# Expert weights of a diffusion backbone: two issuing queues in place of one

## The chip, the cores and the metric

The kernel runs on one core of one Trainium2 chip. Its time is the device time of one execution in microseconds (us). Of the kernel before three executions were timed; one more was taken by the hardware profiler, and all rows of the trace come from that one.

## What is computed

A backbone of two layers over 256 context and 256 latent tokens of width 1024. Layer 0 mixes tokens by gated linear attention and has a dense feed-forward part; layer 1 mixes by RWKV-7 and ends in a mixture of 8 experts, of which each latent token takes 2. The change lies in the mixture alone:

```python
def moe_ffn(h, router, w_gu, w_d):
    logits = (h @ router).astype(jnp.float32)
    top_logits, top_idx = lax.top_k(logits, TOP_K)
    weights = jax.nn.softmax(top_logits, axis=-1)
    combine = jnp.sum(jax.nn.one_hot(top_idx, N_EXPERTS, dtype=jnp.float32) * weights[..., None], axis=-2)
    out = jnp.zeros(h.shape, jnp.float32)
    for e in range(N_EXPERTS):
        out = out + combine[..., e:e + 1] * swiglu(h, w_gu[e], w_d[e])
    return out.astype(h.dtype)
```

`swiglu` is `(silu(a) * b) @ w_d` with `a, b` the halves of `h @ w_gu[e]`. All is float32: `w_gu[e]` is 1024 x 7168, `w_d[e]` 3584 x 1024, 44 MB an expert.

## The kernel before

The 256 latent tokens are routed, and each expert works on the tokens gathered for it, in a fixed number of slots: 64 at most places of the order of work, 112 at places 1 and 3 (CAPS). The expert at place 0 is always expert 0; which expert stands at a later place is read from `EXPERT`, which the vector engine (DVE) writes before it raises `S["route"]`. Experts whose tokens overflow their slots get further turns (`second_items`), which these inputs use only if there are any.

**Weights and rings.** The gate/up weights of an expert come in 32 units (`GU_UNITS`) of 256 rows by 896 columns, laid as 128 partitions x 2 rows of 3584 B, into a ring of 8 slots (`GU_RING`, `gu_slots`). The down weights come in 14 units (`WD_UNITS`) of 256 rows by 1024 columns (rows of 4096 B) into a ring of 7 slots (`WD_RING`, `wd_slots`). PE, the tensor engine, raises `gu_used` and `wd_used` as it finishes a unit, and each slot has a semaphore of its own for arrival (`gu_in`, `wd_in`).

**PE's order in one expert** (`item`, from L1197 on in `@block.tensor`). There are 4 groups g of 8 gate/up units: four for the gate half, four for the up half. Between the halves of group g stand the down units of group g - 1 (`down_units`, L1224), 3 for g = 1, 4 for g = 2, 3 for g = 3, and the last four (10 to 13) come after group 3. Gate/up products are L1186 at places of 64 slots (`turned_products`) and L1243 at places of 112; L1209 gathers the tokens of the next expert, L1197 turns the hidden values back, L1179 scatters the outputs of the expert before. The module-level list `NEED` writes this order out.

**SyncE's order** (`@block.sync`, L486 to L529). SP, the sync engine, first fills both rings (8 gate/up units, then 7 down units, all of expert 0). Then it walks `NEED` once for each expert, and for each unit there it fetches the one that will take the same slot: a gate/up unit 8 further on, or a down unit 7 further on, where need be of the next expert. Each fetch waits for its slot and then issues (L495 for gate/up, L502 for down):

```python
for kind, u in NEED:
    ahead, units = ring_size[kind]
    if u + ahead < units:
        fetch[kind](e, n, [u + ahead])
    elif n + 1 < NE:
        if later is None:
            if n == 0:
                sp.wait_ge(S["route"], 1)
            later = number(n + 1)
        fetch[kind](later, n + 1, [u + ahead - units])
```

So all expert weights go through one queue, in the order in which PE gives slots back.

**GpSimd** (POOL, `@block.gpsimd`) makes masks and constants, and issues some small loads of its own before the mixture: the low-rank weights of RWKV (L616), `rw_g1` (L620), `rw_g2` (L630, L631) and the router's (L637). Its last work before is the constants at L638 to L650; then its program ends.

Of the kernel before, what the change touches and what calls it, by code (L numbers as in the profile page):

```python
# [13 lines left out]
P = 128  # L14
D = 1024
KT = D // P
SEG = 256
# [31 lines left out]
NE, FE = 8, 3584  # L49
# [9 lines left out]
def most_overflow():  # L59

    most = 0
    for parts in itertools.product(range(PARTS), repeat=NE):
# [12 lines left out]
GCOLS = 896  # L75
# [3 lines left out]
GU_UNITS, GU_RING, GU_SLOT = 2 * GROUPS * 4, 8, 2 * GCOLS  # L79
WD_UNITS, WD_RING, WD_SLOT = FE // SEG, 7, 2 * D  # L80
GROUP_DOWN = [[u for u in range(WD_UNITS) if (2 * u + 1) // GT_N == g] for g in range(GROUPS)]
NEED = [unit for g in range(GROUPS)
        for unit in [("gu", 8 * g + kp) for kp in range(4)] + [("wd", u) for u in (GROUP_DOWN[g - 1] if g else [])]
        + [("gu", 8 * g + 4 + kp) for kp in range(4)]] + [("wd", u) for u in GROUP_DOWN[GROUPS - 1]]
# [4 lines left out]
def hybrid_backbone(nc, A, out):  # L89

    ctx = ExitStack()
    with ctx:
# [3 lines left out]
        def sem(name):  # L96
            return ctx.enter_context(nc.semaphore(name))
# [148 lines left out]
        EXPERT = masks2[:, 48:48 + MORE_PARTS].bitcast(mybir.dt.int32)  # L246
# [6 lines left out]
        gu_slots = [ring_arena[:, GU_SLOT * i:GU_SLOT * i + GU_SLOT] for i in range(GU_RING)]  # L253
        wd_slots = [arena[:, 17664 + WD_SLOT * i:17664 + WD_SLOT * i + WD_SLOT] for i in range(WD_RING)]
# [48 lines left out]
        def second_items(eng, item):  # L303

            eng.wait_ge(S["route"], 1)
            with eng.Fori(0, MORE_ITEMS) as x:
                over = eng.value_load(more_i[0:1, bass.ds(x, 1)], min_val=0, max_val=1)
                with eng.If(over > 0):
                    item(eng.value_load(more_i[0:1, bass.ds(x + MORE_ITEMS, 1)], min_val=0, max_val=MORE_PARTS - 1), x + NE)
            return eng.value_load(more_i[0:1, 2 * MORE_ITEMS:2 * MORE_ITEMS + 1], min_val=NE, max_val=NE + MORE_ITEMS)  # L310
# [48 lines left out]
        gu_in = [sem(f"gu_in{i}") for i in range(GU_RING)]  # L359
        wd_in = [sem(f"wd_in{i}") for i in range(WD_RING)]  # L360
# [94 lines left out]
        @block.sync  # L455
        def _(sp):
            for n, name in enumerate(("ctx", "x")):
                sp.dma_start(x_tm[:, 2 * n:2 * n + 2, :],
                             A[name][0].rearrange("(t p) d -> p t d", p=P)).then_inc(S["x_in"], 16)
            for n, pack in enumerate(PACKS):  # L460
                row = 0
                for name, rows in pack:
                    v = A[name]
                    while len(v.shape) > 2:
                        v = v.rearrange("a b ... -> (a b) ...")
                    if len(v.shape) == 2:
                        v = v.rearrange("a b -> (a b)")
                    sp.dma_start(packs[row:row + rows, n, :], v.rearrange("(r c) -> r c", c=P)).then_inc(S["vec_in"], 16)
                    row += rows
            for cid, src in enumerate(chunks):  # L470
                if cid >= RING:
                    sp.wait_ge(*frees[cid - RING])
                for lat, name in enumerate(("rw_k1", "rw_o")):
                    if cid == first[name]:
                        for d in range(2):
                            sp.wait_ge(dv_s[d], DVS.before(lat, SC))
                kk, cc = src.shape[1], src.shape[2]
                dst = ring[:, (cid % RING) * SLOT:(cid % RING) * SLOT + kk * cc].rearrange("p (k n) -> p k n", k=kk)
                sp.dma_start(dst, src).then_inc(w_in[cid % RING], 16)
                if cid == RING - 1:  # L480
                    sp.wait_ge(S["vec_out"], 3)
                    sp.wait_ge(S["x_t_out"], KT)
                    sp.wait_ge(S["zeroed"], 1)
                    for d in range(2):
                        sp.dma_start(W2[16 * d:16 * d + 16, d, :], A["gla_w_g2"][0, d]).then_inc(S["small_in"], 16)
            gu, wd = A["moe_w_gu"][0], A["moe_w_d"][0]  # L486

            def gate_up(e, n, units):

                for u in units:  # L490
                    g, half, kp = u // 8, u // 4 % 2, u % 4
                    col = half * FE + GCOLS * g
                    src = gu[e, 256 * kp:256 * kp + 256, col:col + GCOLS].rearrange("(k p) n -> p k n", p=P)
                    sp.wait_ge(S["gu_used"], GU_UNITS * n + u + 1)
                    sp.dma_start(gu_slots[u % GU_RING].rearrange("p (k n) -> p k n", k=2), src).then_inc(gu_in[u % GU_RING], 16)  # L495

            def down(e, n, units):

                for u in units:
                    src = wd[e, SEG * u:SEG * u + SEG, :].rearrange("(k p) n -> p k n", p=P)  # L500
                    sp.wait_ge(S["wd_used"], WD_UNITS * n + u + 1)
                    sp.dma_start(wd_slots[u % WD_RING].rearrange("p (k n) -> p k n", k=2), src).then_inc(wd_in[u % WD_RING], 16)  # L502

            def number(n):
                return sp.value_load(EXPERT[0:1, bass.ds(n, 1)], min_val=0, max_val=NE - 1)
            gate_up(0, 0, range(GU_RING))
            down(0, 0, range(WD_RING))
            fetch = {"gu": gate_up, "wd": down}
            ring_size = {"gu": (GU_RING, GU_UNITS), "wd": (WD_RING, WD_UNITS)}
            e = 0  # L510
            for n in range(NE):
                later = None
                for kind, u in NEED:
                    ahead, units = ring_size[kind]
                    if u + ahead < units:
                        fetch[kind](e, n, [u + ahead])
                    elif n + 1 < NE:
                        if later is None:
                            if n == 0:
                                sp.wait_ge(S["route"], 1)  # L520
                            later = number(n + 1)
                        fetch[kind](later, n + 1, [u + ahead - units])
                e = later

            def more(x, n):
                e = sp.value_load(EXPERT[0:1, bass.ds(x, 1)], min_val=0, max_val=NE - 1)
                for kind, u in NEED:
                    fetch[kind](e, n, [u])
            second_items(sp, more)  # L529
            for q in range(4):  # L530
                t, h = q // 2, q % 2
                sp.wait_ge(S["out_c"], q + 1)
                sp.dma_start(out[0, P * t:P * t + P, 512 * h:512 * h + 512],
                             OT[:, t, 512 * h:512 * h + 512]).then_inc(S["stored"], 16)
            sp.wait_ge(S["stored"], 64)
# [3 lines left out]
        def _(pool):  # L539
            g = nc.gpsimd  # L540
            n = [0]
# [81 lines left out]
            for r in range(2):  # L623
                half = HEAD_SUM[CH * r:CH * r + CH, :, :]
# [23 lines left out]
            for e in range(NE):  # L648
                g.memset(PLACE_ROW[:, e:e + 1], float(PLACES[e]))
                ins = g.memset(CAP_ROW[:, e:e + 1], float(CAPS[e]))  # L650
            ins.then_inc(S["consts"], 1)


        @block.tensor
        def _(pe):
# [14 lines left out]
            for n, pack in enumerate(PACKS):  # L670
                rows = sum(r for _, r in pack)
                T.transpose(ps[6][:, n * P:n * P + rows], packs[0:rows, n, :], ident[0:rows, 0:rows]).then_inc(S["vec_t"], 1)
# [950 lines left out]
        def _(dve):  # L1623
# [79 lines left out]
            for n in range(3):  # L1703
                rows = sum(r for _, r in PACKS[n])
                dve.wait_ge(S["vec_t"], 3)
                Vv.tensor_copy(vecs[:, n * P:n * P + rows], ps[6][:, n * P:n * P + rows]).then_inc(S["vec_out"], 1)
# [583 lines left out]
```

## Time and profile before

| what | value |
|---|---|
| median of 3 executions | 2482.05 us (2477.44 to 2489.22) |
| profiled execution: its time | 2484.62 us |
| profiled execution: its span | 2482.9 us |
| PE busy | 2273.2 us (92%) |
| DVE, ACT, POOL busy | 657.2, 454.6, 48.6 us |
| DMA moved, in all | 502.60 MB, mean 202 GB/s |
| of it by the hardware queue q1 | 180148 packets, 494.27 MB |
| of it by the software queue q0 | 1616 packets, 5.54 MB |
| gate/up fetches | 256 of 896 KB, 15.9 us from issue to landing (median) |
| down fetches | 112 of 1024 KB, 17.1 us |

Times are counted from the start of the span. PE is the tensor engine, PEld its weight loads, SPq the sync engine's queue of instructions. A line such as "L1186 PE MATMUL" is a line of the kernel's source. The column of the granted clock (PEclk) is a share of TensorE's full 2.4 GHz; 0.5 is 1.2 GHz. The page cuts the span into 40 slices of 62 us; in its GB/s row the slices of the mixture, from the 26th on, read 335 407 363 309 384 406 357 299 403 407 407 407 407 407 177, with one slice or two of lower value for each place of 112 slots.

### The profile page before, as it was taken

Reading aid. Unit: us, or ns where it says so; the run is one execution under the profiler, and the core shown is the slowest. Engines: PE = TensorE matmul, PEld = TensorE weight load, DVE = VectorE, ACT = ScalarE, POOL = GpSimd, SP = SyncE. Lnnn points to the kernel's source line nnn. Section 1 sums busy time; section 2 is a strip of 40 time slices with the busy share of each in tenths; the row PEclk is TensorE's granted clock in tenths of the full one; section 3 lists DMA queues with packets and bytes.
Section 4 is the critical chain, followed back from the end, with each engine's and each line's share of the span. In section 5 each row is a group of like instructions: output and inputs, shape, how many; then the busy total and the mean of one; then the engine's idle time right before and its main releaser. Section 6 shows DMA issues by size and latency. Waiting matters only on the chain.

```text
span 2482.9 us, 43079 instructions
## 1 busy us (share of the span) xinstructions
PE 2273.2 (92%) x19363; PEld 1418.4 (57%) x19364; DVE 657.2 (26%) x1175; ACT 454.6 (18%) x771; POOL 48.6 (2%) x165
## 2 busy tenths in 40 slices
PE   6999869899999999897997997999999999898986
PEld 3474644344446877787877876457736763333332
DVE  1032460400000035777467753100010001000102
ACT  3134011200000116454423433000000000000001
POOL 0000000400000000000000000000000000000000
PEclk8999889999999999999999998999999999898988
DMA  7254101622223462102340026899899989999994
GB/s 259 85 187 164 56 1 51 197 92 68 85 68 119 145 234 96 35 4 86 114 153 4 4 81 237 335 407 363 309 384 406 357 299 403 407 407 407 407 407 177
DMA packets 181950, 502.60 MB, mean 202 GB/s; under 512 B 9570, under 2 KB 73380, under 8 KB 175620
## 3 DMA queue, kind: packets, MB, share of 16 engines
q1 hardware_dynamic: 180148, 494.27, 53.4%
q0 software_dynamic: 1616, 5.54, 0.7%
q8 instruction: 155, 2.54, 0.4%
q14 instruction: 31, 0.25, 0.0%
HBM read 498.72 MB, written 1.05 MB: 201 GB/s over the span
## 4 chain that ended last, share of the span: by engine, by line
PE 39%; SPq 6%; DMA 5%; DVE 4%; issue 2%; ACT 1%; DVEq 0%; ACTq 0%
PE banks L1224 7%; PE banks L968 7%; PE banks L1186 7%; PE banks L1243 7%; DMA ring_arena<-in_moe_w_gu 5%; SPq L495 4%; SPq L502 3%; PE banks L735 3%; PE banks L1197 1%; PE banks L1120 1%; PE banks L1209 1%; PE banks L1179 1%; DVE ring_arena L1987 1%; PE banks L915 1%; PE banks L928 1%
## 5 line engine op out<-in xcount | busy, mean ns | idle before, releaser
L1186 PE MATMUL banks<-ring_arena 128*64 128x448 f32 x1536 | 321.9, 569 | 46.1 <-DMA ring_arena<-in_moe_w_gu 46.1
L735 PE MATMUL banks<-ring_arena 128*128 128x256 f32 (+1 forms) x1024 | 314.9, 466 | 15.4 <-DVE ring_arena L1793 9.2
L872 PE MATMUL banks<-ring_arena 128*128 128x512 f32 x704 | 305.4, 597 | 6.4 <-ACT ring_arena L1308 6.1
L735 PEld LDWEIGHTS banks<-ring_arena 128*128 128x128 f32 x1024 | 195.5, 192 | 134.2 <-issue 101.8
L1224 PE MATMUL banks<-ring_arena 128*64 128x512 f32 (+1 forms) x896 | 254.5, 613 | 7.0 <-DVE ring_arena L2204 7.0
L1186 PEld LDWEIGHTS banks<-ring_arena 128*64 128x64 f32 x1536 | 110.7, 143 | 238.3 <-issue 219.1
L968 PE MATMUL banks<-ring_arena 64*64 64x128 f32 (+1 forms) x6144 | 203.5, 256 | 36.9 <-DVE ring_arena L1992 19.5
L872 PEld LDWEIGHTS banks<-ring_arena 128*128 128x128 f32 x704 | 134.7, 192 | 176.3 <-issue 175.2
L968 PEld LDWEIGHTS banks<-ring_arena 64*64 64x64 f32 x6144 | 190.8, 135 | 44.0 <-issue 29.7
L1224 PEld LDWEIGHTS banks<-ring_arena 128*64 128x64 f32 (+1 forms) x896 | 91.3, 151 | 155.2 <-issue 154.1
L1243 PEld LDWEIGHTS banks<-ring_arena 128*64 128x64 f32 x3584 | 171.8, 137 | 9.4 <-issue 9.2
L1243 PE MATMUL banks<-ring_arena 128*64 128x112 f32 x3584 | 174.8, 259 | 0.0
L885 PE MATMUL banks<-ring_arena 128*128 128x256 f32 x704 | 157.4, 380 | 0.9 <-DVE ring_arena L1808 0.9
L885 PEld LDWEIGHTS banks<-ring_arena 128*128 128x128 f32 x704 | 133.0, 190 | 26.1 <-issue 6.7
L2212 DVE TENSOR_TENSOR ring_arena<-ring_arena,banks 128x448 f32<-128x448 f32 x24 | 14.9, 621 | 457.4 <-PE banks L1186 457.4
L1333 ACT ACTIVATE ring_arena<-banks 128x256 f32<-128x256 f32 (+2 forms) x94 | 40.2, 441 | 293.4 <-PE banks L735 178.4
L1494 ACT COPY ring_arena<-banks 128x1024 f32<-128x1024 f32 (+1 forms) x80 | 72.4, 929 | 110.8 <-DVE ring_arena L1987 97.7
L1595 ACT ACTIVATE ring_arena<-banks 128x448 f32<-128x448 f32 x24 | 13.1, 545 | 397.0 <-PE banks L1186 397.0
L1808 DVE TENSOR_TENSOR ring_arena<-ring_arena,banks 128x512 f32<-128x512 f32 x22 | 15.1, 688 | 260.3 <-PE banks L872 260.3
L2217 DVE TENSOR_TENSOR ring_arena<-ring_arena,banks 128x448 f32<-128x448 f32 (+1 forms) x16 | 8.3, 560 | 263.6 <-PE banks L1243 263.6
L1634 DVE RECIPROCAL rstd<-std 128x512 f32<-128x512 f32 (+1 forms) x11 | 30.5, 2771 | 145.3 <-ACT std L1292 136.1
L1403 ACT ACTIVATE ring_arena<-banks 128x512 f32<-128x512 f32 x22 | 13.1, 597 | 272.2 <-PE banks L872 272.2
(340 smaller groups left out, 2008.3 us busy)
## 6 DMA issues: line engine op xcount, KB each, us to landing
ring_arena<-in_moe_w_gu SPq DMA_DIRECT2D x256, 896.0 KB, 15.9
ring_arena<-in_moe_w_d SPq DMA_DIRECT2D x112, 1024.0 KB, 17.1
ring_arena<-in_mod_w SPq DMA_DIRECT2D x48, 1024.0 KB, 6.7
ring_arena<-in_ff_w_gu SPq DMA_DIRECT2D x22, 1024.0 KB, 5.1
ring_arena<-in_ff_w_d SPq DMA_DIRECT2D x22, 1024.0 KB, 4.9
ring_arena<-in_rw_w_rkv SPq DMA_DIRECT2D x20, 1024.0 KB, 5.4
ring_arena<-in_gla_w_in SPq DMA_DIRECT2D x12, 1024.0 KB, 5.5
ring_arena<-in_gla_w_out SPq DMA_DIRECT2D x4, 1024.0 KB, 6.6
```

Source lines behind the costliest of these rows:

```text
L495: sp.dma_start(gu_slots[u % GU_RING].rearrange("p (k n) -> p k n", k=2), src).then_inc(gu_in[u % GU_RING], 16)
L502: sp.dma_start(wd_slots[u % WD_RING].rearrange("p (k n) -> p k n", k=2), src).then_inc(wd_in[u % WD_RING], 16)
L735: ins = T.matmul(b[:, 0:width], w[:, k, j * P:j * P + P], src[:, k, :], start=(k == 0), stop=(k == KT - 1))
L872: ins = T.matmul(ps[4 * (p % 2) + 2 * ab + j][:, :], w[:, k, j * P:j * P + P], H2[:, k, :], start=(k == 0), stop=(k == KT - 1))
L885: ins = T.matmul(ps[4 * half + j // 2][:, cols], w[:, k, j * P:j * P + P], HID[:, 2 * i + k, tok_cols(half)], start=(i == 0 and k == 0 and ...
L968: ins = T.matmul(bank[rows[1 - r if cross and p >= HP // 2 else r], p, 0:x.shape[-1]], lhs[rows[r], p, :], x, start=first and p % (HP // 2 ...
L1186: ins = T.matmul(ps[2 * half][slots_at(h, CH), 0:BLOCK], XG[:, 2 * kp + kk, 0:CH], w[:, kk, BLOCK * h:BLOCK * h + BLOCK], start=(kp == 0 a ...
L1224: ins = T.matmul(ps[6 + h][slots_at(h, cap), :], HX[:, 2 * u + k, 0:cap], w[:, k, 512 * h:512 * h + 512], start=(u == 0 and k == 0), stop= ...
L1243: ins = T.matmul(bank[CH * h:CH * h + CH, (c % 4) * CAP:(c % 4) * CAP + cap], w[:, kk, c * P + CH * h:c * P + CH * h + CH], XG[:, 2 * kp + ...
L1333: C.activation(dst, src, func, **kw).then_inc(S["pj_out"], 1)
L1494: C.copy(w[d]["ZT"][:, :, half], scan_banks(d, 0)[:, :, half]).then_inc(za_s[d], 1)
L1634: link(Vv.reciprocal(rstd[:, 0:width], std[:, 0:width]))
```

## The change

The down fetches go from SP to GpSimd. SP now issues only gate/up units, in plain order, and each waits for its slot in that ring; GpSimd issues only down units, after its constants (L650), and each waits for its slot in the down ring. `NEED` is no longer read. Both engines wait for `S["route"]` once, read the expert's number for themselves, and both run `second_items`. What is fetched, the slots and PE's program stay as they are.

```diff
-            gate_up(0, 0, range(GU_RING))
-            down(0, 0, range(WD_RING))
-            fetch = {"gu": gate_up, "wd": down}
-            ring_size = {"gu": (GU_RING, GU_UNITS), "wd": (WD_RING, WD_UNITS)}
-            e = 0
-            for n in range(NE):
-                later = None
-                for kind, u in NEED:
...
+            for u in range(GU_UNITS):
+                gate_up(0, 0, u)
+            sp.wait_ge(S["route"], 1)
+            for n in range(1, NE):
+                e = sp.value_load(EXPERT[0:1, bass.ds(n, 1)], min_val=0, max_val=NE - 1)
+                for u in range(GU_UNITS):
+                    gate_up(e, n, u)
...
+            wd = A["moe_w_d"][0]
+
+            def down(e, n, u):
+
+                src = wd[e, SEG * u:SEG * u + SEG, :].rearrange("(k p) n -> p k n", p=P)
+                pool.wait_ge(S["wd_used"], WD_UNITS * n + u + 1)
+                pool.dma_start(wd_slots[u % WD_RING].rearrange("p (k n) -> p k n", k=2), src).then_inc(wd_in[u % WD_RING], 16)
+            for u in range(WD_UNITS):
+                down(0, 0, u)
+            pool.wait_ge(S["route"], 1)
+            for n in range(1, NE):
+                e = pool.value_load(EXPERT[0:1, bass.ds(n, 1)], min_val=0, max_val=NE - 1)
+                for u in range(WD_UNITS):
+                    down(e, n, u)
...
+            second_items(pool, more_down)
```

## Rows read from the trace of the kernel before

**Rows 1.** The page's part 4: the chain that ended last, by engine.
```profile
PE 39%; SPq 6%; DMA 5%; DVE 4%; issue 2%; ACT 1%; DVEq 0%; ACTq 0%
```
**Rows 2.** PE's waits, 1540 to 2483 us: us in total, times, longest.
```profile
PE banks L1186 <- DMA ring_arena<-in_moe_w_gu: 46.1, 18, 7.6
```
**Rows 3.** Stretches of places 1 and 5: us, busy of each engine (x instructions), PEclk, DMA share, GB/s.
```profile
1710.00:1740.00 30.00, 30.00 (x347) 20.62 (x344) 1.66 (x3) 0.89 (x2) 0.00 (x0) 1.00 0.92 320
...
2137.00:2246.00 109.00, 96.33 (x493) 39.93 (x489) 9.99 (x28) 5.52 (x11) 0.00 (x0) 0.94 1.03 407
```
**Rows 4.** SP's queue in order of time, expert 0: start, us, units issued.
```profile
1560.17 20.08 SPq L495 DMA_DIRECT2D ring_arena<-in_moe_w_gu  x12
1581.60 3.80 SPq L502 DMA_DIRECT2D ring_arena<-in_moe_w_d  x3
1586.54 16.79 SPq L495 DMA_DIRECT2D ring_arena<-in_moe_w_gu  x8
1603.37 7.84 SPq L502 DMA_DIRECT2D ring_arena<-in_moe_w_d  x4
```
**Rows 5.** PE in order of time, expert 0: start, us, x8 instructions a unit.
```profile
1579.67 5.32 PE L1224 MATMUL banks<-ring_arena 128*64 128x512 f32 x24
...
1600.03 7.04 PE L1224 MATMUL banks<-ring_arena 128*64 128x512 f32 x32
...
1617.54 4.73 PE L1186 MATMUL banks<-ring_arena 128*64 128x448 f32 x24
...
1630.91 6.42 PE L1186 MATMUL banks<-ring_arena 128*64 128x448 f32 x24 [3.50 <-DMA ring_arena<-in_moe_w_gu]
```
**Rows 6.** The chain in order of time: unit 31 of places 0 and 7.
```profile
1620.25 17.30 DMA ring_arena<-in_moe_w_gu
1637.60 1.72 PE banks L1186 x8
...
2430.54 18.00 DMA ring_arena<-in_moe_w_gu
```
**Rows 7.** Queues in 1459 to 1461 us: packets, MB, share; then stretches as in rows 3.
```profile
q0 software_dynamic: 168, 0.60, 79.0%
q1 hardware_dynamic: 196, 0.20, 29.5%
...
1458.00:1460.00 2.00, 2.00 (x11) 1.77 (x10) 1.78 (x6) 0.00 (x0) 0.00 (x0) 1.00 1.07 389
...
1462.00:1466.00 4.00, 4.00 (x18) 1.71 (x18) 0.08 (x1) 3.93 (x10) 0.00 (x0) 1.00 1.10 347
```
**Rows 8.** POOL in order of time; last, the only weight-loading queue in 1455 to 1458.
```profile
1454.59 0.58 POOL L630 DMA_DIRECT2D ring_arena<-in_rw_g  x1 [259.98 <-DVE x_stream L2058]
...
1529.74 0.09 POOL L650 MEMSET ring_arena<- 128x1 f32 x1
...
q1 hardware_dynamic: 840, 0.86, 88.2%
```
**Rows 9.** PE in order of time, end of place 4 and start of place 5.
```profile
2039.44 3.68 PE L1209 MATMUL banks<-ring_arena 128*128 128x64 f32 x32
...
2122.18 1.72 PE L1186 MATMUL banks<-ring_arena 128*64 128x448 f32 x8 [0.29 <-DMA ring_arena<-in_moe_w_gu]
...
2137.74 3.79 PE L1209 MATMUL banks<-ring_arena 128*128 128x64 f32 x32
...
2160.70 3.25 PE L1186 MATMUL banks<-ring_arena 128*64 128x448 f32 x8 [5.95 <-DMA ring_arena<-in_moe_w_gu]
```
**Rows 10.** SP's queue in order of time, at the start and at place 4.
```profile
1512.90 5.94 SPq L495 DMA_DIRECT2D ring_arena<-in_moe_w_gu  x8
1525.77 10.46 SPq L502 DMA_DIRECT2D ring_arena<-in_moe_w_d  x7
...
2044.95 20.09 SPq L495 DMA_DIRECT2D ring_arena<-in_moe_w_gu  x12
```
**Rows 11.** A stretch as in rows 3, behind the stall of expert 0.
```profile
1631.00:1637.00 6.00, 6.00 (x24) 2.28 (x24) 0.00 (x0) 0.00 (x0) 0.00 (x0) 0.72 1.03 406
```

More of the change, by code:

```diff
@@ L485, in _ @@
                         sp.dma_start(W2[16 * d:16 * d + 16, d, :], A["gla_w_g2"][0, d]).then_inc(S["small_in"], 16)
[L486 to L505, printed above, removed]
-            gate_up(0, 0, range(GU_RING))
@@ L507, in _ @@
-            down(0, 0, range(WD_RING))
-            fetch = {"gu": gate_up, "wd": down}
-            ring_size = {"gu": (GU_RING, GU_UNITS), "wd": (WD_RING, WD_UNITS)}
-            e = 0
-            for n in range(NE):
-                later = None
-                for kind, u in NEED:
[L514 to L523, printed above, removed]
+            gu = A["moe_w_gu"][0]
@@ new lines, in gate_up @@
+            def gate_up(e, n, u):
+                g, half, kp = u // 8, u // 4 % 2, u % 4
+                col = half * FE + GCOLS * g
+                src = gu[e, 256 * kp:256 * kp + 256, col:col + GCOLS].rearrange("(k p) n -> p k n", p=P)
+                sp.wait_ge(S["gu_used"], GU_UNITS * n + u + 1)
+                sp.dma_start(gu_slots[u % GU_RING].rearrange("p (k n) -> p k n", k=2), src).then_inc(gu_in[u % GU_RING], 16)
+            for u in range(GU_UNITS):
+                gate_up(0, 0, u)
@@ L525, in more @@
+            sp.wait_ge(S["route"], 1)
[3 more added lines that the diff above has]
+                    gate_up(e, n, u)
             def more(x, n):
                 e = sp.value_load(EXPERT[0:1, bass.ds(x, 1)], min_val=0, max_val=NE - 1)
-                for kind, u in NEED:
-                    fetch[kind](e, n, [u])
+                for u in range(GU_UNITS):
+                    gate_up(e, n, u)
@@ L651, in _, with more_down @@
             ins.then_inc(S["consts"], 1)
+            wd = A["moe_w_d"][0]
[10 more added lines that the diff above has]
+                    down(e, n, u)
+            def more_down(x, n):
+                e = pool.value_load(EXPERT[0:1, bass.ds(x, 1)], min_val=0, max_val=NE - 1)
+                for u in range(WD_UNITS):
+                    down(e, n, u)
+            second_items(pool, more_down)
         @block.tensor
```

## The prediction

> **What bounds the kernel now.** I read the chain first [rows 1]: PE holds 39% of the span, SP's queue 6% and DMA 5%, and that DMA share is all gate/up weights. The change touches only how expert weights are fetched, so I went to the stretch where experts run, 1550 to 2465 us. Of PE's waits there, 46.1 us are for gate/up weights; none is for down weights [rows 2]. The table by stage shows why [rows 3]. The experts with 64 slots (places 0, 2, 4 to 7) run with the DMA engines full, at 407 GB/s at place 5; those with 112 (places 1 and 3) are PE's, and DMA falls to 320 GB/s because both rings are full. A light expert needs 32 gate/up units of 917,504 B and 14 down units of 1,048,576 B; at 407 GB/s these take 2.254 and 2.576 us, so an expert takes 72.1 + 36.1 = 108.2 us. PE alone needs about 98 us: from 2039.4 to 2137.7 with its stalls at place 4 it is 98.3 [rows 9]. So places 5 to 7 go at the pace of bytes, and places 0 and 2 start with full rings and overdraw them near their end.
>
> **How the order of bytes sets the stall.** In expert 0 SP issues 12 gate/up units (8 to 19), 3 down (7 to 9), 8 gate/up (20 to 27), 4 down (10 to 13), then 28 to 31 [rows 4]. This is the order in which PE gives slots back: SP's one queue is seldom held by a wrong slot, so little head-of-line blocking is there to remove. PE's wait for unit 28 ends at 1630.91 [rows 5]. It stands behind 20 gate/up and 7 down units and itself: 21 x 2.254 + 7 x 2.576 = 65.4 us. A landing clock with its zero at 1630.9 - 65.4 = 1565.5 must put unit 31 at 1565.5 + 24 x 2.254 + 18.0 = 1637.6; the chain has 1620.25 + 17.30 = 1637.55 [rows 6]. The model holds, and I use it for the rest. By it, unit 27 lands before at 1565.5 + 20 x 2.254 + 7.7 = 1618.3, ahead of PE's need at about 1620.7 (1617.54 plus two units of 1.55 after unit 25 [rows 5]): no stall. One stall of 3.5 us at unit 28 and one of 0.26 follow.
>
> **Part 1, down weights on their own queue.** What do two queues do to each other? The nearest row is 1459 to 1461 us, where GpSimd's load of rw_g2 (rows of 4096 B) meets SP's rw_w_o (rows of 1024 B): 168 packets of the one, 196 of the other [rows 7]. That is packet for packet, not in order of issue: SP's queue had been moving data alone for 3 us before [rows 8]. Down and gate/up rows are 4096 and 3584 B, 256 of each in a unit, so while both queues hold work the units go in pairs of 2.254 + 2.576 = 4.83 us. The Trainium skill (DMA: Bandwidth & Descriptors, "Queues, rings and completion order") says each engine takes turns between queue rows by whole packet; the trace agrees, at 168 to 196.
>
> Now expert 0 after. Down units 10 to 13 have slots from 1600.03 + 7.04/4 = 1601.8 on [rows 5]; by the landing clock gate/up 22 or 23 is then on its way, and in the order before they would have waited for unit 27. GpSimd issues a load of 512 KB in 0.58 us [rows 8], so one of 1024 KB in some 1.2 (an estimate), and its first data come late: issued 1454.59, none until 1458 [rows 8]. So they start sharing at 1602 to 1606 and need four pairs, 19.3 us. By the landing clock units 24 to 27, wanted from about 1614 on, come about 4.8 us apart instead of 2.25, and unit 27 lands only when all seven down units are through: 1565.5 + 20 x 2.254 + 18.0 = 1628.6. This holds for any share that serves down first, so it is the worst case of displacement too. Then PE does unit 27 (1.55), down(2) (5.32 as issued [rows 5], 0.17 of it beside the next) and units 28 to 31 (6.2, all landed by 1637.6, as the next expert's down units, freed only from 1632, come too late): 1628.6 + 1.55 + 5.15 + 6.2 = 1641.5. Before, unit 31 began at 1637.60 [rows 6], so ended at 1639.25. So **+2.2 us**, though the stalls themselves grow from 3.8 to about 8 us.
>
> The same order, load and stall (3.8 us) are at place 2: **+2.2**. PE's experts 1 and 3 pass it on whole, since they end with both rings full. At place 4 it is swallowed: place 5 waits 5.95 us at its unit 8 for bytes [rows 9]. From 2044.95, when units 8 to 19 of place 4 are issued [rows 10], DMA doesn't rest. Bytes from there: 24 x 2.254 + 7 x 2.576 + 3 x 108.2 = 396.7 us. They are the same bytes after, and with 8 gate/up slots outstanding (18 us of DMA) and the 4 down slots freed meanwhile (10 us), against PE's longest stretch without giving back a gate/up slot, from 2123.8 to about 2143 (2137.74 + 3.79 + 1.5) [rows 9], DMA has no cause to idle. Last, the tail. Unit 31 of place 7 lands at 2430.54 + 18.00 = 2448.5 [rows 6] in either kernel. But unit 27 now lands just four units earlier, 2448.5 - 9.0 = 2439.5, with down(2) and four units of PE behind it: 2439.5 + 12.9 = 2452.4 against 2448.5 + 1.7 = 2450.2. **+2.2**. Sum: 6.6 us.
>
> **The clock.** After the 3.5 us stall the granted clock is 0.72 over the 6 us from 1631 [rows 11]: 0.28 x 6 x 2 = 3.4 us of them at 1.2 GHz. That was free, as units came at DMA's pace. After, such a piece may fall on down(2), which is on the path: at most 3.4/2 = 1.7 us, at least 0. Three places; I take half, **+2.5**.
>
> **Part 2, SP without down weights.** SP issues 32 instead of 46 per expert. In full stages its issues take about 2 us each, which is the queue pushing back at DMA's pace and not SP's own cost: with the queue empty, 8 units are issued in 5.94 us [rows 10]. So 0. Nothing else is queued behind SP but the stores.
>
> **Part 3, GpSimd.** Its last older work ends at 1529.8 [rows 8], so the first 7 down units start some 4 us after SP's 1525.77 [rows 10]. The cover: SP's last of them goes out by 1536.2 and the next fetch not before 1560.17 [rows 4, 10], and PE wants the first down unit at 1579.67 [rows 5]. Cost 0; without the cover it would be 4 us, to which the added first-data latency of 4 comes. Issues: 14 of some 1.2 us per expert, beside 98 us. Its waits on slots and on `route` hold up only down fetches, and no later engine waits for GpSimd. A down slot is refilled half an expert ahead, 49 us, so a few us of latency are hidden; below that cover PE would stall on L1224.
>
> **Part 4, the shared rate.** Does a mix move 407 GB/s? In 1459 to 1461 it is 0.80 MB in 2 us, 400, where the packets alone (1024 B at 347 [rows 7], 4096 B taken at 407) would give 393: +2%. The window 1458 to 1460 gives 389 [rows 7]. Pairs at 414 take 4.75 us, at 389 they take 5.05. Shared pairs on the path: 7 + 3 x 14 = 49 from place 4 on, 7 each in places 0 and 2: 63. Hence -5 to +14 us; I take 0, since the two-us row lies nearest to it.
>
> **Sum:** 6.6 + 2.5 = +9 us. The profiled execution took 2484.62 (span 2482.9), 2.6 above the median 2482.05. It becomes 2493.7; on the median's footing **2491 us**, +0.37%. I call within 0.5% (12.4 us: 2469.6 to 2494.5) no change, which is about what a measurement of this kernel can tell.
>
> **Rivals.**
> A. *No displacement* (0.18): GpSimd's late data and SP's head start keep the old order where it matters. For it: first data 3.5 us or more after issue. Against: packet for packet in rows 7. Then 0 us: 2482. The Trainium skill (same page, "Issuing engines are not separate DMA queues") says that a second issuer only saves issue time; priced by that alone the time would be 2482 too.
> B. *The mix is slower* (0.22), the one that ends clearly slower: while both queues hold work the engines move 389 instead of 407. 63 pairs x 0.22 = 14 us on top of 9: 2505. It decides from about 3.5 us more than my sum, pairs of 4.89 (402 GB/s). For it: 389 and its neighbour, 400. Against: both are short, beside 1 KB rows. The Trainium skill (same page, "Latency and other measured facts") suspects that software rings slow two of 16 engines; no row shows it.
> C. *The mix is faster* (0.10): at 414, 5 us back: 2486. To come out over 0.5% faster, pairs must drop to 4.83 - 21.5/63 = 4.49 us, 438 GB/s; no row of two us shows it.
> D. My forecast (0.50), own range 2484 to 2497 (no clock loss and +2% of the pairs, up to all three dips and some noise).
>
> **Chances.** Faster 0.04 (the end of C). Slower: B 0.21, and 0.14 of D above 2494.5: 0.35. Same 0.61. The range goes from just under A, 2477, to just over B, 2508.
>
> **What the profile after would show.** Down issues on GpSimd's queue, x112, and a software queue of some 117 MB. In expert 0, several stalls of 1 to 3 us on L1186 between 1614 and 1630 in place of one of 3.5 at 1627.4; gate/up waits of PE over 50 us where before 46.1; the place 0 end some 2 to 4 us later, the same at place 2; 407 GB/s in places 5 to 7; last gate/up landing 4 to 6 us later. Wrong, if L1224 waits for down weights, if places 5 to 7 take other than 108 to 109 us each (rate), or if place 0 ends when it did (A).

## The result, and the profile after

The changed kernel takes 2491.15 us (median of 20, 2485.98 to 2498.9) against 2482.27 of the kernel before (median of 20, 2474.49 to 2491.23): ratio 1.0033, 95% interval 1.0022 to 1.0044. A second series gave 1.0044 (1.0028 to 1.0059). So it is slower, by 9 to 12 us, as forecast in sign. Both ratios are under the 0.5% up to which the forecast speaks of no change; the second one's interval reaches over it.

The page of the changed kernel, its queues and its two kinds of expert fetch (packets, MB, share of the 16 engines; then count, KB, us from issue to landing):

```profile
span 2486.2 us, 43149 instructions
...
q1 hardware_dynamic: 149684, 376.82, 41.1%
q0 software_dynamic: 32080, 122.99, 13.0%
...
ring_arena<-in_moe_w_gu SPq DMA_DIRECT2D x256, 896.0 KB, 16.5
ring_arena<-in_moe_w_d POOLq DMA_DIRECT2D x112, 1024.0 KB, 12.9
```

Down units land sooner (12.9 us, 17.1 before), gate/up units later (16.5, before 15.9). That is the change in two lines: the down units, fetched half an expert ahead (7 of 14), gained speed at the cost of the gate/up units, fetched a quarter ahead (8 of 32). The changed kernel's source lines stand one lower: L1186 of before is L1185 here, L1224 is L1223.

The stretches of place 5 on and of place 1 that answer to [rows 3]:

```profile
2145.00:2250.00 105.00, 95.90 (x472) 39.02 (x472) 9.99 (x28) 4.45 (x9) 9.05 (x13) 0.92 1.03 407
...
1710.00:1740.00 30.00, 30.00 (x388) 22.14 (x385) 1.66 (x3) 0.89 (x2) 1.95 (x3) 1.00 0.91 322
```

407 and 322 GB/s, before 407 and 320: the mix moves bytes as fast as one queue did. GpSimd's issues in expert 0, down units 7 to 9 and then 10 to 13 (start, us, and the idle time ahead with its releaser):

```profile
1585.72 0.71 POOL L637 DMA_DIRECT2D ring_arena<-in_moe_w_d  x1 [47.07 <-PE banks L1223]
...
1606.25 0.71 POOL L637 DMA_DIRECT2D ring_arena<-in_moe_w_d  x1 [16.38 <-PE banks L1223]
1607.97 0.72 POOL L637 DMA_DIRECT2D ring_arena<-in_moe_w_d  x1 [1.00 <-PE banks L1223]
```

Each goes out as its slot comes free. Unit 10, issued from 1606.25, has no data before 1610: in 1606 to 1610 us only q1 moves packets, so the first data come some 4 us after the issue. From then on the two queues share. In 1618 to 1622 us (queue: packets, MB, share):

```profile
q0 software_dynamic: 225, 0.86, 53.6%
q1 hardware_dynamic: 228, 0.77, 48.8%
```

One packet of a down unit goes for one of a gate/up unit (by the MB 210 rows of 4096 B and 215 of 3584 B; some packets carry no rows), though SP had issued its own up to unit 27 at 1605.82, ahead of down unit 10. What that does to gate/up is in the chain in order of time, to be read against [rows 6], and in PE's instructions in order of time, against [rows 5]:

```profile
1605.82 26.66 DMA ring_arena<-in_moe_w_gu
1632.52 1.72 PE banks L1185 x8
```

```profile
1620.69 2.18 PE L1185 MATMUL banks<-ring_arena 128*64 128x448 f32 x8 [2.11 <-DMA ring_arena<-in_moe_w_gu]
1622.80 3.15 PE L1196 MATMUL banks<-ident,ring_arena 64*128 64x64 f32 x16
1625.88 3.08 PE L1185 MATMUL banks<-ring_arena 128*64 128x448 f32 x8
1630.22 1.72 PE L1185 MATMUL banks<-ring_arena 128*64 128x448 f32 x8 [1.27 <-DMA ring_arena<-in_moe_w_gu]
1632.52 1.72 PE L1185 MATMUL banks<-ring_arena 128*64 128x448 f32 x8 [0.57 <-DMA ring_arena<-in_moe_w_gu]
1634.08 5.32 PE L1223 MATMUL banks<-ring_arena 128*64 128x512 f32 x24
1639.23 6.18 PE L1185 MATMUL banks<-ring_arena 128*64 128x448 f32 x32
```

Unit 27 takes 26.66 us from issue to landing, where units of the kernel before took 17 to 18 [rows 6]. This execution reached the first gather of the mixture at 1553.78 us, 3.9 later than the one before (1549.91), so times must be taken from the gather. Unit 27 lands 1632.5 - 1553.8 = 78.7 us after it. The forecast's landing clock had 1628.6 - 1549.9 = 78.7. Before down(2), the down units 7 to 9 (L1223 x24), there is now a row of short waits; units 28 to 31 behind it are all there.

### The profile page after: what moved, and what is told of

Read it like the earlier page. It is cut to its first block, busy times and chain, and to the rows that moved or that the text cites. A ratio compares the mean times of both kernels' runs of the same rounds, so it can differ in the third digit from the quotient of the medians.

```text
span 2486.2 us, 43149 instructions
## 1 busy us (share of the span) xinstructions
PE 2277.2 (92%) x19363; PEld 1417.1 (57%) x19364; DVE 656.8 (26%) x1175; ACT 454.2 (18%) x771; POOL 128.4 (5%) x278
## 4 chain that ended last, share of the span: by engine, by line
PE 40%; DMA 10%; DVE 4%; issue 2%; ACT 1%; SPq 0%; DVEq 0%; ACTq 0%
DMA ring_arena<-in_moe_w_gu 10%; PE banks L1223 8%; PE banks L1185 7%; PE banks L1242 7%; PE banks L967 7%; PE banks L734 3%; PE banks L1208 1%; PE banks L1119 1%; PE banks L1196 1%; PE banks L1178 1%; DVE ring_arena L1986 1%; PE banks L914 1%; DVE ring_arena L1991 1%; PE banks L927 1%; ACT ring_arena L1493 0%
## 5 line engine op out<-in xcount | busy, mean ns | idle before, releaser
L1185 PE MATMUL banks<-ring_arena 128*64 128x448 f32 x1536 | 326.5, 573 | 44.5 <-DMA ring_arena<-in_moe_w_gu 44.4
L1223 PE MATMUL banks<-ring_arena 128*64 128x512 f32 (+1 forms) x896 | 252.0, 606 | 7.0 <-DVE ring_arena L2203 7.0
L1185 PEld LDWEIGHTS banks<-ring_arena 128*64 128x64 f32 x1536 | 108.9, 142 | 241.8 <-issue 181.8
L1223 PEld LDWEIGHTS banks<-ring_arena 128*64 128x64 f32 (+1 forms) x896 | 91.0, 150 | 154.9 <-issue 153.9
L637 POOL DMA_DIRECT2D ring_arena<-in_moe_w_d x112 | 79.9, 714 | 810.6 <-PE banks L1223 805.1
## 6 DMA issues: line engine op xcount, KB each, us to landing
ring_arena<-in_moe_w_gu SPq DMA_DIRECT2D x256, 896.0 KB, 16.5
ring_arena<-in_moe_w_d POOLq DMA_DIRECT2D x112, 1024.0 KB, 12.9
```

The source lines that it names most:

```text
L637: pool.dma_start(wd_slots[u % WD_RING].rearrange("p (k n) -> p k n", k=2), src).then_inc(wd_in[u % WD_RING], 16)
L1185: ins = T.matmul(ps[2 * half][slots_at(h, CH), 0:BLOCK], XG[:, 2 * kp + kk, 0:CH], w[:, kk, BLOCK * h:BLOCK * h + BLOCK], start=(kp == 0 a ...
L1223: ins = T.matmul(ps[6 + h][slots_at(h, cap), :], HX[:, 2 * u + k, 0:cap], w[:, k, 512 * h:512 * h + 512], start=(u == 0 and k == 0), stop= ...
```

## Stages of several executions

One execution varies by several us ahead of the mixture, which no expert fetch touches but for the first units. So each kernel below was also read by its stages: the first gather's start, the time from there to the last gate/up product of place 7 split at the end of place 3, and the rest to the end of the span. The times of whole executions stand beside them.

| execution | its time | gather starts | places 0 to 3 | place 4 to last product | rest | mixture |
|---|---|---|---|---|---|---|
| before, first | 2484.62 | 1549.9 | 489.5 | 410.9 | 32.6 | 933.0 |
| before, second | 2488.71 | 1556.7 | 490.1 | 411.0 | 29.2 | 930.3 |
| before, third | 2488.91 | 1551.2 | 489.5 | 411.4 | 34.9 | 935.9 |
| after, first | 2487.79 | 1553.8 | 489.8 | 411.7 | 30.9 | 932.4 |
| after, second | 2487.2 | 1552.0 | 490.8 | 413.7 | 29.1 | 933.7 |
| after, third | 2490.4 | 1548.8 | 496.0 | 412.6 | 31.4 | 940.0 |
| after, fourth | 2496.08 | 1556.9 | 493.2 | 414.5 | 29.9 | 937.6 |

And the last gate/up product of a place, from that place's gather: place 0 before 89.4, 89.8, 89.9, after 91.6, 92.5, 91.1, 91.5; place 2 before 84.6, 84.8, 84.1, after 86.0, 86.2, 86.8, 86.8.

## The experiments

### The kernel before and the changed kernel, once more

No edit. Is the cost in the mixture at all?

> The kernel before, once more, for the spread of its stages from one execution to the next. The profiled executions of before and after differ by 3.3 us of span, of which 3.9 lie ahead of the mixture (its first gather starts at 1549.9 and 1553.8 us) and -0.5 in it; the medians differ by 8.9. Theory (displaced gate/up units cost in the mixture, TensorE's clock gives some back or not): the time ahead of the mixture varies by several us between executions of one kernel, so this run's first gather starts anywhere in 1548 to 1555. Rival (the cost lies ahead of the mixture, in what GpSimd's longer program does there): it starts at 1549 to 1551 again.

> The changed kernel, once more. Theory: the ratio is 1.003 again; the first gather starts anywhere in 1548 to 1555 us; in place 0 the last gate/up product ends 91 to 92 us after the first gather's start (89.3 before), place 0 as a whole is 0 to 2.5 us longer than before's 103.35. Rival (cost ahead of the mixture): first gather at 1553 to 1555 again, and mixture no longer than 933 us. Rival (slower software queue): places 5 to 7 take more than 109 us each at under 405 GB/s.

> The changed kernel once more, for its stages alone. Its 12 times in the second series lie in two heaps, 2482.7 to 2488.1 (4) and 2494.0 to 2499.3 (8), and the profiled ones so far, 2487.8 and 2487.2, are both of the lower one; their mixture took 932.4 and 933.7 us, against 933.0 and 930.3 in the kernel before. Theory: an execution of the upper heap has its 7 us in the mixture, by dips of the granted clock behind the many short waits; places 0 and 2 would be at 105.5 and 100.5 us or the end longer. Rival: it has them ahead of the mixture.

> The changed kernel, a fourth profile of its stages. In three, the mixture took 932.4, 933.7 and 940.0 us and started at 1553.8, 1552.0 and 1548.8. Theory (cost in the mixture, its size set by the dips of the clock): mixture at 932 to 941, with the last gate/up product of places 0 and 2 at 91 to 92.5 and 86 to 87 us after the gather. Rival (cost ahead of it): start at 1554 or later.

> The kernel before, a third profile of its stages. In two, the mixture took 933.0 and 930.3 us, started at 1549.9 and 1556.7, and had the last gate/up product of places 0 and 2 at 89.4 to 89.8 and 84.6 to 84.8. Theory: mixture at 928 to 934 and the same 89.4 to 89.8 and 84.6 to 84.8; so the upper values of the changed kernel don't occur here. Rival (the dips alone make 940 in either kernel): 936 or more.

The kernel before as a run of its own: 2483.02 us, ratio 1.0002 (0.9988 to 1.0015), so two series of the same kernel agree. The gather starts anywhere from 1549 to 1557 in both kernels, on average 1552.6 and 1552.9, so the profiles show no cost ahead of the mixture (with a spread of 8 us and seven profiles, 2 or 3 us there can't be excluded). In the mixture, the last gate/up products of places 0 and 2 are 2.0 us later each on average, with no overlap between the kernels. Places 0 to 3 together cost 2.7 us (489.7 to 492.5), the stretch from place 4 to the last product 2.0 (411.1 to 413.1). Against expectation the rest is 1.9 us shorter (32.2 to 30.3), and the third profile of before reached 935.9, above the 934 expected. Both come from one execution: in the third of before the span goes on for 17.8 us after PE's last instruction, in the six others for 12.0 to 12.8. Those 5 us lie behind the issue of the last store, where neither kernel differs; what they are wasn't found. Counted to PE's last instruction the mixture takes 918.9 us before and 923.6 after: 4.7 more.

The changed kernel's 12 times in the second series seemed to lie in two heaps, 2482.7 to 2488.1 and 2494.0 to 2499.3. The first series of 20 has no such gap. The one profile in the upper range, the fourth, has a late gather (1556.9) as well as a long mixture (937.6), and the longest mixture, the third's, came with the earliest gather (1548.8). So neither side of the question put to the third profile is borne out alone.

The clock shows in one group of instructions, down(3) of place 0, the last four down units. The changed kernel's second and third profile, each with the late gate/up units first and the 32 matmuls of down(3) last:

```profile
1624.92 3.25 PE L1185 MATMUL banks<-ring_arena 128*64 128x448 f32 x8 [3.10 <-DMA ring_arena<-in_moe_w_gu]
1628.97 3.25 PE L1185 MATMUL banks<-ring_arena 128*64 128x448 f32 x8 [0.79 <-DMA ring_arena<-in_moe_w_gu]
1632.01 6.40 PE L1223 MATMUL banks<-ring_arena 128*64 128x512 f32 x24
...
1649.66 7.09 PE L1223 MATMUL banks<-ring_arena 128*64 128x512 f32 x32 [1.17 <-DVE ring_arena L2203]
```

```profile
1618.94 1.72 PE L1185 MATMUL banks<-ring_arena 128*64 128x448 f32 x8 [1.18 <-DMA ring_arena<-in_moe_w_gu]
1623.76 5.04 PE L1185 MATMUL banks<-ring_arena 128*64 128x448 f32 x16 [3.09 <-DMA ring_arena<-in_moe_w_gu]
1628.63 5.32 PE L1223 MATMUL banks<-ring_arena 128*64 128x512 f32 x24
...
1645.19 10.05 PE L1223 MATMUL banks<-ring_arena 128*64 128x512 f32 x32 [1.17 <-DVE ring_arena L2203]
```

The same 32 matmuls take 7.09 us in the first of the two (and in the first profile) and 10.05 in the second (9.85 in the fourth profile); in all three profiles of the kernel before they took 8.78. In the first of the two the clock was down early, among units that came late anyway (8 matmuls in 3.25 us instead of 1.72), and was back for down(3). In the second less was lost early (16 matmuls in 5.04 us) and down(3) ran longest at the lower clock. Both show the landing distance of a pair: 1624.92 - 1620.09 = 4.83 us in the one (the unit before began at 1620.09), 1623.76 - 1618.94 = 4.82 in the other.

### The other order in one queue

```diff
+MIXED_NEED = []
+for _g in range(GROUPS):
+    _d = [("wd", u) for u in (GROUP_DOWN[_g - 1] if _g else [])]
+    _h = [("gu", 8 * _g + kp) for kp in range(4)]
+    for _i in range(4):
+        MIXED_NEED += _d[_i:_i + 1] + _h[_i:_i + 1]
+    MIXED_NEED += [("gu", 8 * _g + 4 + kp) for kp in range(4)]
+MIXED_NEED += [("wd", u) for u in GROUP_DOWN[GROUPS - 1]]
...
-                for kind, u in NEED:
+                for kind, u in (MIXED_NEED if CAPS[n] == CH else NEED):
```

> One queue on SyncE as before, but at the places of 64 slots the down fetches are issued alternately with the gate/up fetches ahead of which they come free, as two queues would move them. Theory (it is the order of the bytes, whoever issues them): place 0's last gate/up product ends 91 to 92 us after its first gather, as in the changed kernel, and the time is 2484 to 2494, ratio 1.001 to 1.005. Rivals (GpSimd or its software queue costs): no slower than the kernel before, ratio 0.999 to 1.001, and 89.3 us.

2502.44 us, ratio 1.0082 (1.0059 to 1.0105), last product of place 0 at 95.6 us. The sign is the theory's, the size is not: twice the changed kernel's loss, and above the range expected. SP's queue in order of time, and a stretch of the end of place 4 and of place 5:

```profile
1580.66 9.34 SPq L503 DMA_DIRECT2D ring_arena<-in_moe_w_gu  x6
1600.14 0.37 SPq L510 DMA_DIRECT2D ring_arena<-in_moe_w_d  x1
```

```profile
2140.00:2250.00 110.00, 97.03 (x478) 39.11 (x478) 10.38 (x31) 4.45 (x9) 0.00 (x0) 0.94 1.01 397
```

From 1590.0 to 1600.1 SP sits at a down slot that isn't free, with gate/up fetches behind it whose slots are. This is a head-of-line wait, which the kernel before seldom has [rows 4], and the DMA-bound stretch runs at 397 GB/s instead of 407; that the one causes the other is my reading, no run separates them. So the run shows that early down units in one queue do harm without any software queue, but it mixes two causes and doesn't measure the displacement by itself.

### All weights on the software queue, in the old order

The loop over `NEED` moved from SP to GpSimd as it stands, with the first 8 gate/up units issued ahead of the router's load:

```diff
+            gate_up(0, 0, range(GU_RING))
             pool.wait_ge(S["post_done"], 4 * KT)
             pool.dma_start(RT[:, :, :], A["moe_router"][0].rearrange("(k p) n -> p k n", p=P)).then_inc(S["rt_in"], 16)
...
+            down(0, 0, range(WD_RING))
...
+                for kind, u in NEED:
```

> All expert weights by GpSimd on the software queue, in the order of the kernel before: one queue again, but the other one. The router's load now stands behind the first 8 gate/up units, which may put the mixture's start 0 to 3 us later. Theory (what costs is the displaced order): in the mixture nothing changes against the kernel before, 930 to 933 us from the first gather to the end, last gate/up product of place 0 at 89.4 to 90 us, places 5 to 7 at 107 to 109 us and 407 GB/s; ratio 0.999 to 1.002. Rival (the software queue itself is slower, by descriptors or by latency): places 5 to 7 at over 110 us each or under 405 GB/s, ratio above 1.003.

2487.58 us, ratio 1.0013 (1.0001 to 1.0026), 3.4 us over before. In the one profile the mixture takes 930.3 us, as before, and the gather starts at 1556.8, late in the range of before; last product of place 0 at 89.2. Two stretches in the DMA-bound places:

```profile
2150.00:2250.00 100.00, 88.34 (x420) 34.61 (x418) 9.99 (x28) 2.54 (x5) 31.05 (x43) 0.90 1.02 407
2250.00:2350.00 100.00, 90.01 (x446) 36.77 (x444) 8.15 (x20) 4.45 (x9) 31.75 (x44) 0.91 1.02 407
```

407 GB/s with every expert byte on the software queue: its rate is not lower. But places 2 and 4 had their last products at 86.4 and 85.9, 1.9 and 1.6 us over the mean of before, which the theory didn't have. At place 2 the wait for unit 28 is 5.0 us (3.8 in the second profile of before), and the 32 matmuls behind it take 8.76 us, against 8.15. The 4 us to first data of a software fetch could do the first, but I didn't isolate it. This is as much as the changed kernel is late at place 2, so there the last product alone doesn't tell displacement from latency; and of the changed kernel's 9 us, up to these 3.4 could be the price of the software queue and not of the order (unless the router's load, which stands behind eight more issues here, has its part in them).

### Later down units: in one queue, and in two

Within a group the down fetches go out after the gate/up fetches of the second half:

```diff
+LATE = [unit for g in range(GROUPS)
+        for unit in [("gu", 8 * g + kp) for kp in range(8)] + [("wd", u) for u in (GROUP_DOWN[g - 1] if g else [])]]
+LATE += [("wd", u) for u in GROUP_DOWN[GROUPS - 1]]
...
-                for kind, u in NEED:
+                for kind, u in LATE:
```

> One queue on SyncE as before, but within a group the down fetches go out after the gate/up fetches of the second half, four units later. Theory: with gate/up units in front, unit 28 lands in place 0 at 10.3 us less on the landing clock, PE waits for none, and the last gate/up product ends 5.6 us earlier (84 us after the first gather in place of 89.3); the same at place 2; at place 7 the four last down units land after gate/up unit 31 and beside PE's own work, which takes 10 to 11 us off the end. Sum -20 us, 2462 (2456 to 2470). Rival (the order doesn't matter, or DMA idles because down fetches come late): 2478 to 2490, or PE waits for down weights on its L1224.

2473.21 us, ratio 0.9959 (0.9944 to 0.9974). Faster than both, by half of what I expected (9 us under before for 20). Last products at 83.6 and 78.7 (places 0 and 2), 0.1 and 0.3 us earlier than worked out (5.6 us before the 89.3 and 84.6 of the kernel before), and no wait for bytes there. But places 1 and 3 took 147.3 and 148.0 us instead of 143.9, with gate/up waits of 1.7 and 2.8: seven down units in a row now stood ahead of unit 8 of the next expert.

The same in two queues, on top of the changed kernel:

```diff
                 pool.wait_ge(S["wd_used"], WD_UNITS * n + u + 1)
+                if u >= WD_RING and isinstance(n, int):
+                    last = 23 if u < WD_RING + 3 else 31
+                    pool.wait_ge(gu_in[last % GU_RING], 16 * (last // GU_RING + 1) + 16 * (GU_UNITS // GU_RING) * n)
```

> The changed kernel, with one more wait: in each of the first 8 places GpSimd fetches down units 7 to 9 only when gate/up unit 23 has landed, and down units 10 to 13 only when gate/up unit 31 has. So no down unit in these two groups shares the engines with gate/up units that are wanted first. Theory: the displacement's cost goes and the late order's gain comes, last gate/up product of place 0 at 84 to 86 us after its gather (91.6 and 92.5 in the changed kernel), no wait of PE for gate/up weights there, ratio 0.994 to 0.998. Rival (GpSimd's queue costs whatever the order): ratio 1.003 or more. A third way: the first data of a software fetch come so late that PE waits at L1223's place for down units 10 to 13; then place 0 gets back to 103 us or more.

2483.06 us, ratio 0.9997 (0.9984 to 1.0010). The third way of the expectation came. PE in order of time, place 0:

```profile
1634.02 6.18 PE L1188 MATMUL banks<-ring_arena 128*64 128x448 f32 x32
...
1649.41 1.94 PE L1226 MATMUL banks<-ring_arena 128*64 128x512 f32 x8 [0.37 <-DMA ring_arena<-in_moe_w_d]
1654.19 1.94 PE L1226 MATMUL banks<-ring_arena 128*64 128x512 f32 x8 [2.84 <-DMA ring_arena<-in_moe_w_d]
1659.05 3.62 PE L1226 MATMUL banks<-ring_arena 128*64 128x512 f32 x8 [2.92 <-DMA ring_arena<-in_moe_w_d]
```

The gate/up products are done as early as in the late order (83.6 us), and then PE waits for down units, 35.9 us in all eight places, which land 4.78 and 4.86 us apart: each shares the engines with a gate/up unit of the next expert that nobody wants yet. The queues in 1650 to 1658 us:

```profile
q0 software_dynamic: 456, 1.74, 54.3%
q1 hardware_dynamic: 452, 1.52, 48.2%
```

So the sharing works in both directions.

> gated_two_queues with gates three landings earlier: down units 7 to 9 wait for gate/up unit 20, 10 to 13 for 28. In gated_two_queues PE's last gate/up product of place 0 came 6 us sooner (83.6 us), but it then waited 6.1 us for down units that landed 4.8 us apart, each paired with a gate/up unit of the next expert. Theory (a pair takes 4.83 us whichever of the two is wanted, so two queues can't put down units in front once they are the ones wanted): a part of the 36 us of waits for down units goes, the gate/up waits grow again; places 0 and 2 at 100 to 103 and 94 to 98 us, ratio 0.995 to 0.999, still slower than late_one_queue. Rival (the gate was simply late): waits for down units under 5 us in all and a time like late_one_queue's, 2470 to 2476.

The edit is `last = 20 if u < WD_RING + 3 else 28`. 2470.42 us, ratio 0.9952 (0.9936 to 0.9968). PE's waits for down units are 11.3 us, for gate/up 16.2. The ratio lies in the range of both sides; the time is the rival's (though it had under 5 us of waits for down units), and "still slower than late_one_queue" was wrong: the two can't be told apart. Places 0 and 2 still carry 0.9 and 3.6 us more than there (98.5 and 95.8 against 97.6 and 92.1), and places 1 and 3 carry 3.4 and 4.1 less (143.9 each). By one wait ahead of the down fetches the same two queues, the software one included, are some 20 us faster than in the changed kernel. So what the software queue costs by itself is small beside what the order does.

### Slack by place

```diff
...
+    LATE += [("gu", 8 * _g + kp) for kp in range(4)] + ([("wd", -u) for u in range(WD_RING - len(GROUP_DOWN[GROUPS - 1]), WD_RING)] if _g == 0 else [])
+    LATE += [("gu", 8 * _g + 4 + kp) for kp in range(4)] + [("wd", u) for u in (GROUP_DOWN[_g - 1] if _g else [])]
...
```

(a negative number is a down fetch of the next expert, made after its first four gate/up fetches)

> One queue on SyncE; as late_one_queue, but the four down units of which the slots come free at the end of an expert are fetched after gate/up units 8 to 11 of the next, not ahead of them. In late_one_queue seven down units in a row stood ahead of unit 8, and places 1 and 3 took 147.3 and 148.0 us in place of 143.9, with waits of 1.7 and 2.8 us for gate/up units. Theory: that comes back, places 1 and 3 at 143.9, and the time is 6 to 8 us under late_one_queue's 2473: 2466 (2462 to 2471). Rival (the loss in places 1 and 3 only moves to the DMA-bound places): no faster than late_one_queue, 2470 to 2476.

2489.07 us, ratio 1.0020 (1.0007 to 1.0034): a miss. Places 1 and 3 are back at 143.9, but places 2 and 4 rose from 92.1 and 90.8 to 99.3 and 100.2, with gate/up waits of 7.4 us at place 2 where late_one_queue has none. Then the choice by place (SP's loop walks `late(n)` in place of `NEED`):

```diff
+def late(n):
+
+    heavy, next_heavy = CAPS[n] != CH, n + 1 < NE and CAPS[n + 1] != CH
...
+        if g == 0 and heavy:
+            order += [("wd", -u) for u in range(WD_RING - len(GROUP_DOWN[GROUPS - 1]), WD_RING)]
...
+    return order + ([] if next_heavy else [("wd", u) for u in GROUP_DOWN[GROUPS - 1]])
...
```

> One queue on SyncE. The order of late_one_queue for experts of 64 slots, that of late_spread (the four down units after gate/up units 8 to 11) only where the next expert has 112 slots. late_one_queue lost 3.4 and 4.1 us in places 1 and 3, late_spread won these back but lost 7 to 9 us in places 2 and 4, where four down units stood among the gate/up units of an expert that had no slack. Theory (each unit must stand behind those wanted sooner, and each place has its own slack): places 0 to 4 at about 97.6, 143.9, 92.1, 143.9, 91 to 95 us, time 2466 (2460 to 2471), ratio 0.991 to 0.996. Rival (what is won ahead of place 4 is paid back as waits in the DMA-bound places): no faster than late_one_queue, 2470 to 2476.

**2467.95 us, ratio 0.9935 (0.9916 to 0.9954)**, six executions, the lowest median of all (2470.42 and 2473.21 are next, and their intervals overlap with this one), 15 us under the kernel before in the same series and 23 under the changed one's median. Places 0 to 4: 97.6, 143.9, 92.1, 143.9, 90.8. PE in order of time, the group of [rows 5] again:

```profile
1622.59 4.73 PE L1201 MATMUL banks<-ring_arena 128*64 128x448 f32 x24
1627.15 5.32 PE L1239 MATMUL banks<-ring_arena 128*64 128x512 f32 x24
1632.30 6.18 PE L1201 MATMUL banks<-ring_arena 128*64 128x448 f32 x32
```

and the end of place 7, chain in order of time, against [rows 6]:

```profile
2404.35 17.61 DMA ring_arena<-in_moe_w_gu
...
2422.01 1.72 PE banks L1201 x8
2423.73 5.15 PE banks L1239 x24
2428.88 6.01 PE banks L1201 x32
```

No wait in the first; in the second the last wait for bytes ends four units sooner, at unit 27, and 28 to 31 and the down units follow without one. By the table's stages: places 0 to 3 take 477.5 us (489.7 before), place 4 to the last product 402.6 (411.1): 12.2 and 8.5 us.

## Why the prediction was right

It had 2491 us and the measured median is 2491.15. The sign and its cause are as forecast; that the two numbers agree this closely is luck. The measured difference is known to some 5 us (5.5 to 10.9), the profiles place only half of it, and one term of the sum came out otherwise. Step by step:

**Displacement, +2.2 each at places 0, 2 and 7.** The mechanism is shown: packets of the two queues go one for one (225 to 228), and units land 4.82 and 4.83 us apart, where the forecast had 4.83. Unit 27 lands 78.7 us after the gather, as worked out. Last products are 2.0 us later at places 0 and 2, though at place 2 the run on the software queue alone was as late. From place 4 to the last product of place 7 the mixture is 2.0 longer. Place 4's own last product is 2.5 us later (86.8 for 84.2), and the whole stretch grows by 2.0 only, which fits that place 4's delay is swallowed. The forecast had the sharing from one load [rows 7], and read it a little too well: 0.60 MB are about 147 rows of 4096 B, so some 20 of the 168 packets carry no rows, and rows stood 147 to 196; here they stand 210 to 215. The rule of the Trainium skill (DMA: Bandwidth & Descriptors, "Queues, rings and completion order"), turns by packet between queue rows, agrees with the trace at 225 to 228.

**Rate of the mix, 0.** Shown: 407 GB/s, and 407 with all bytes on the software queue. Rivals B and C fall. The Trainium skill's suspicion of slower engines under software rings (DMA: Bandwidth & Descriptors, "Latency and other measured facts") shows in no rate here: 407 with them and without.

**Rival A, no displacement, and with it the price of issue time alone,** falls: the gate/up units land later, in pairs with down units.

**GpSimd's part, 0.** Its issues take 0.71 us each (I had estimated 1.2), the gather starts no later by the profiles, and PE never waits for a down unit. The order of before on GpSimd's queue was 3.4 us slower all the same, so 0 is right for the issues and open for the queue.

**Clock, +2.5, bounds 0 to 1.7 a place.** This term was wrong. I had one dip in mind, hidden before and exposed after, and took 0 as its lower bound. The kernel before had a second dip that I didn't count, in down(3): 8.78 us for the 32 matmuls at places 0 and 2, in all three profiles. After, the eight such groups of the four profiles take 7.09 us five times and 9.85 to 10.05 three times. The dip that I meant is there, but rarer: down(2) takes 6.40 us in place of 5.32 in one of four executions at place 0, and 6.52 and 6.72 in two of four at place 7; this is within the 2.0 of the last products. In down(3) a place gains 1.7 us or loses 1.1 to 1.3, by execution, and the mean is a gain of 0.6 a place. That is how places 0 to 3 come to +2.7 where the last products have 2.0 + 2.0.

**The stalls.** I said they would grow from 3.8 to about 8 us at place 0, and to over 50 in all. At place 0 the waits sum to 4.2 in the first two profiles, and in all places to 44.4 to 54.2 over the four, beside 46.1 to 52.4 in the three of before. What I had counted as wait is in part spent in matmuls at half the clock, between two late units. The sum of waits says little; the landing of the unit that ends the group says all.

**The sign by place.** I had set 108 to 109 us each for places 5 to 7. Place 5 took 107.2 to 112.2 us in the changed kernel, but 106.8 to 109.7 in the kernel before too, so that sign could not tell a lower rate; the rate of 407 GB/s does.

What stays open is the size. To PE's last instruction the profiles show 4.7 us more, all of it accounted for by the last products and down(3); the medians show 8.9. The profiled executions of the kernel before lay 2 to 7 us above its median, those of the changed kernel 4 below to 5 above its own (of the first series), and the gather's start spreads over 8 us, so seven profiles don't fix a difference of 4 us. Whether the rest is the clock, the latency of the software queue or something ahead of the mixture was not seen.

**Still seen wrong in my expectations:** the sum of the late order (-20, measured -9: places 1 and 3 gave 7.5 back, and down(3) of place 7 took 9.9 us at the lower clock), the order with spread down units (2489 for 2466), the mixed order (head of line), the early gate.

## What to carry to other kernels

A second queue can remove head-of-line waits (this kernel had few), but it also removes priority: while both hold work, the two streams go packet for packet, whichever is wanted first. Before splitting a queue, ask whether its order is already the order in which slots come free (then the split alone has nothing to win), and which stream has less slack. Order fetches by deadline rather than by release: the same bytes at the same 407 GB/s gave 2468 to 2491 us by their order. And the slack must be known place by place: the same late order with four units moved gave 2489 us or 2468, by the experts for which it was done.

## What the runs showed of the hardware that I had not expected

- The software queue moves bytes as fast as the hardware one for loads of 0.9 and 1 MB in rows of 3.5 and 4 KB: 407 GB/s alone and mixed, at 0.71 us of GpSimd per load. Its first data come some 4 us after the issue (1606.25 to 1610).
- Two queues with work share packet for packet (225 to 228, and 456 to 452), whichever was issued first.
- Where the clock falls moves with the pattern of waits: 32 equal matmuls of down(3) take 7.09 us to 10.05, by place and execution. In the changed kernel's first profile the granted clock is 0.50 over all of 1622 to 1628 us, amid the short waits; in the kernel before it is 1.00 over 1618 to 1624, the same distance from its gather.
- Without any change in its work, the stretch ahead of the mixture takes 1549 to 1557 us.
